# The first mixer's attention output projection in rounded products of split operands, with GpSimd doing the conv branch's gate and residual

**Trace summary.** The page is one execution under the profiler, slowest core; times in us unless marked ns, Lnnn a source line. Parts: engine busy times, 40 slices in busy tenths (PEclk is TensorE's granted clock), DMA queues, the critical chain, the costliest instruction groups (busy, mean ns, idle before and its releaser), DMA issues.

```text
span 1396.9 us, 20076 instructions
## 1 busy us (share of the span) xinstructions
PE 1375.9 (98%) x6962; PEld 1138.2 (81%) x6962; DVE 1243.3 (89%) x1351; ACT 1020.6 (73%) x1300; POOL 82.8 (6%) x156
## 2 busy tenths in 40 slices
PE   8999999999999999999999999999999999999996
PEld 5866999997967888888888888888888888888885
DVE  7796888877999988999998898989889899999998
ACT  3464444454567888888888888888898888888884
POOL 1000000000015730000000000000000000001000
PEclk9999999999999999999999999999999999999998
DMA  9997797976765999999999999999999999999970
GB/s 369 406 404 282 286 366 294 366 279 250 262 251 202 406 414 382 388 377 378 386 377 381 375 386 376 374 392 375 379 383 384 372 360 397 366 379 391 413 300 33
DMA packets 206038, 486.92 MB, mean 349 GB/s; under 512 B 6003, under 2 KB 30739, under 8 KB 205983
## 3 DMA queue, kind: packets, MB, share of 16 engines
q1 hardware_dynamic: 200272, 470.30, 89.3%
q10 hardware_dynamic: 3550, 8.03, 1.5%
q0 software_dynamic: 2160, 7.87, 1.4%
HBM read 475.70 MB, written 10.49 MB: 348 GB/s over the span
## 4 chain that ended last, share of the span: by engine, by line
PE 92%; DVE 4%; ACT 1%; DMA 1%; issue 1%; ACTq 0%; POOL 0%; SPq 0%; DVEq 0%
PE ps L2115 27%; PE ps L2117 27%; PE ps L2116 27%; PE ps L2311 2%; PE ps L2135 2%; PE ps L2503 2%; PE ps L2327 1%; PE ps L2263 1%; DVE ada_acc L1305 1%; DMA raw<-in_w_ada_dram 1%; DVE cv L1519 0%; PE ps L2451 0%; PE ps L2043 0%; ACTq L962 0%; PE ps L2041 0%
## 5 line engine op out<-in xcount | busy, mean ns | idle before, releaser
L1709 DVE TENSOR_TENSOR low<-raw,w_hi 128x1024 fp32r<-128x1024 f32 x448 | 530.9, 1222 | 26.1 <-ACT w_hi L1063 17.6
L1063 ACT ACTIVATE w_hi<-raw 128x1024 fp32r<-128x1024 f32 x448 | 470.6, 1062 | 83.8 <-PE ps L2117 78.7
L2116 PE MATMUL ps<-low,h_hi 128*128 128x512 f32 x896 | 348.8, 389 | 0.0
L2115 PE MATMUL ps<-w_hi,h_lo 128*128 128x512 f32 x672 | 266.5, 397 | 0.7 <-DVE low L1709 0.7
L2117 PE MATMUL ps<-w_hi,h_hi 128*128 128x512 f32 x672 | 262.2, 390 | 0.0
L2116 PEld LDWEIGHTS ps<-low,h_hi 128*128 128x128 f32 x896 | 168.4, 188 | 33.8
L2116 PE MATMUL ps<-low,hid_hi 128*128 128x512 f32 x448 | 174.4, 389 | 0.0
L1709 DVE TENSOR_TENSOR low<-raw,e_hi 128x1024 fp32r<-128x1024 f32 x112 | 137.0, 1223 | 19.5 <-ACT e_hi L1063 19.4
L2117 PEld LDWEIGHTS ps<-w_hi,h_hi 128*128 128x128 f32 x672 | 126.1, 188 | 27.1
L2115 PEld LDWEIGHTS ps<-w_hi,h_lo 128*128 128x128 f32 x672 | 126.2, 188 | 25.8 <-DVE low L1709 1.1
L1709 DVE TENSOR_TENSOR low<-raw,hx_lo 128x1024 fp32r<-128x1024 f32 x112 | 136.9, 1222 | 3.7
(11 more groups left out here) (457 smaller groups left out, 2323.1 us busy)
## 6 DMA issues: line engine op xcount, KB each, us to landing
raw<-in_moe_w_gate_dram SPq DMA_DIRECT2D x56, 2048.0 KB, 9.6
raw<-in_moe_w_up_dram SPq DMA_DIRECT2D x56, 2048.0 KB, 9.9
raw<-in_moe_w_down_dram SPq DMA_DIRECT2D x56, 2048.0 KB, 9.4
raw<-in_w_ada_dram SPq DMA_DIRECT2D x20, 2048.0 KB, 12.0
raw<-in_ffn_w_gate_dram SPq DMA_DIRECT2D x11, 1024.0 KB, 8.2
raw<-in_ffn_w_up_dram SPq DMA_DIRECT2D x11, 1024.0 KB, 10.7
raw<-in_ffn_w_down_dram SPq DMA_DIRECT2D x11, 1024.0 KB, 7.1
raw<-in_w_ada_dram SPq DMA_DIRECT2D x16, 512.0 KB, 10.2
```

Source lines behind the costliest of these rows:

```text
L1063: act.activation(e_hi[k % ERING], raw[moe_slot(m)][:, (k % 4) * UNIT:(k % 4 + 1) * UNIT], ACT.Copy).then_inc(unit_hi, 1)
L1709: dve.tensor_tensor(low[moe_slot(m)][:, part], raw[moe_slot(m)][:, part], e_hi[k % ERING].bitcast(F32), ALU.subtract).then_inc(unit_lo, 1)
L2115: pe.matmul(o, x_lo, hi, start=first, stop=False, skip_group_check=True)
L2116: pe.matmul(o, x_hi, lo, start=False, stop=False, skip_group_check=True)
```

**Timings so far.**

| what | value |
|---|---|
| median of 3 runs | 1398.63 us (1397.47 to 1398.94) |
| the profiled execution's own time | 1398.62 us |
| its span in the trace | 1396.9 us |
| TensorE products busy | 1375.9 us (98%) |
| VectorE busy | 1243.3 us (89%) |
| ScalarE busy | 1020.6 us (73%) |
| GpSimd busy | 82.8 us (6%) |
| share of the chain that ended last: TensorE, VectorE | 92%, 4% |

**Task.**

```python
def hybrid_mixer(h, cos, sin, w_in, q_norm_g, kv_norm_g, w_uq, w_ukv, conv_w, mix_norm_g, w_o):
    ...
    attn = causal_mla_attention(q_nope, q_rope, k_nope, k_rope, v)      # (1, 256, 512)
    conv = gate_b * causal_short_conv(gate_c * u, conv_w)               # (1, 256, 512)
    y = jnp.concatenate([rms_norm(attn, mix_norm_g[:D_ATTN]),
                         rms_norm(conv, mix_norm_g[D_ATTN:])], axis=-1)
    return y @ w_o                                                      # (1024, 1024)

for l in range(DEPTH):
    ...
    h = x * (1 + scale1) + shift1
    y = hybrid_mixer(h, ...)
    x = layer_norm(DEEPNORM_ALPHA * x + gate1 * y, ln1_g[l], ln1_b[l])
```

**Modification.** In the first layer the attention rows are split into a high and a low part (`a_hi` by ScalarE, `a_lo` by VectorE), and so is the weight's attention half (`oa_hi`, `oa_lo`, four units of 1024 columns). The projection is done by `three`, the first token tile's two halves together. GpSimd multiplies x by ALPHA in place, and multiplies the conv rows by the gate and adds the scaled x (`conv_part`); the second tile's in two halves. VectorE multiplies the attention rows by their factor and the gate into a buffer of its own and adds them. Two pairs of semaphores are joined, which shifts some counts.

```diff
+Y_FIRST = 3
...
+        a_hi = hx_lo1
+        a_lo = cv_lo[:, :, :].rearrange("p c t -> p (c t)")[:, 0:CC * T].rearrange("p (c t) -> p c t", c=CC)
+        oa_hi = [b[:, :, :].rearrange("p c t -> p (c t)") for b in (hx_hi0, hx_lo0, hx_hi1)] + [w_mix[:, 2, :]]
...
+        att_first = kr_t[:, :, :].rearrange("p c t -> p (c t)")
...
                 pool.tensor_tensor(sq[:, 0, :], sq[:, 0, :], sq[:, 1, :], ALU.add).then_inc(conv_folded, 1)
+
+                def conv_part(t, cols):
+                    link(pool.tensor_tensor(yv[:, t, cols], yv[:, t, cols], gate1[:, cols], ALU.mult))
+                    pool.tensor_tensor(yv[:, t, cols], yv[:, t, cols], x_sb[:, t, cols], ALU.add).then_inc(y_final, 1)
+
+                if l == 0:
+                    for t in range(TT):
+                        ins = pool.tensor_scalar(x_sb[:, t, :], x_sb[:, t, :], ALPHA, None, ALU.mult)
+                    link(ins)
+                    pool.wait_ge(bank7_free, bank7(("ada", 0, 2, 1)) + 1)
+                    pool.wait_ge(yc_ready, 1)
+                    conv_part(0, slice(0, D))
                 for b in range(2):
                     pool.wait_ge(attn_sq, 2 * l + b + 1)
                     ins = pool.tensor_tensor(sq[:, 2 * b, :], sq[:, 2 * b, :], sq[:, 2 * b + 1, :], ALU.add)
                     link(ins)
                 pool.tensor_tensor(sq[:, 0, :], sq[:, 0, :], sq[:, 2, :], ALU.add).then_inc(attn_folded, 1)
+                if l == 0:
+                    for half in range(2):
+                        pool.wait_ge(yc_ready, 2 + half)
+                        conv_part(1, slice(half * 512, (half + 1) * 512))
...
-                if l == 0:
+
+                def oa_unit(c):
+                    if c == 0:
+                        wait_load(act, ("oa", 0))
+                    act.activation(oa_hi[c], slot_of(("oa", 0))[:, c * UNIT:(c + 1) * UNIT], ACT.Copy).then_inc(out_hi_ready, 1)
+
+                if l == 0:
+                    oa_unit(0)
                     drain_ada(0, 3, 0)
+                    oa_unit(1)
                 act.wait_ge(yc_mm, 3 * l + 2)
                 conv_rows(1, 0, 3).then_inc(yc_ready, 1)
                 if l == 0:
...
                     act.activation(sq[:, 2 * b:2 * b + 2, :], ps[:, b, :].rearrange("p (h q) -> p h q", h=2),
                                    ACT.Square).then_inc(attn_sq, 1)
+                    if l == 0:
+                        act.wait_ge(conv_sq, 1)
+                        for h in (2 * b, 2 * b + 1):
+                            e = act.activation(a_hi[:, h, :], ps[:, b, (h % 2) * T:(h % 2 + 1) * T], ACT.Copy,
+                                               scale=prm_col(l, "mix_norm_g", h))
+                        e.then_inc(attn_hi, 1)
...
+                else:
+                    oa_unit(2)
                 act.wait_ge(yc_mm, 3 * l + 3)
                 conv_rows(1, 1, 6).then_inc(yc_ready, 1)
+                if l == 0:
+                    oa_unit(3)
...
                 if l == 0:
-                    dve.wait_ge(conv_sq, l + 1)
+
+                    def oa_low(c):
+                        cols = slice(c * UNIT, (c + 1) * UNIT)
+                        dve.wait_ge(out_hi_ready, c + 1)
+                        dve.tensor_tensor(low_of(("oa", 0))[:, cols], slot_of(("oa", 0))[:, cols], oa_hi[c].bitcast(F32),
+                                          ALU.subtract).then_inc(out_lo_ready, 1)
+
+                    oa_low(0)
+                    oa_low(1)
                     for h in range(HEADS):
                         if h % 2 == 0:
-                            dve.wait_ge(attn_sq, 2 * l + h // 2 + 1)
-                        ins = dve.tensor_scalar(a_t[:, h, :], ps[:, h // 2, (h % 2) * T:(h % 2 + 1) * T],
-                                                prm_col(l, "mix_norm_g", h), None, ALU.mult)
+                            dve.wait_ge(attn_hi, h // 2 + 1)
+                        ins = dve.scalar_tensor_tensor(a_lo[:, h, :], ps[:, h // 2, (h % 2) * T:(h % 2 + 1) * T],
+                                                       prm_col(l, "mix_norm_g", h), a_hi[:, h, :].bitcast(F32),
+                                                       ALU.mult, ALU.subtract)
                     ins.then_inc(attn_scaled, 1)
+                    oa_low(2)
+                    oa_low(3)
...
                     if l == 0:
-                        dve.wait_ge(yc_ready, 3 * l + (1, 3)[t])
-                        link(dve.scalar_tensor_tensor(yv[:, t, cols], ps[:, (4, 2)[t] + half, :], grr[:, 1, t:t + 1],
-                                                      yv[:, t, cols], ALU.mult, ALU.add))
-                        link(dve.tensor_tensor(yv[:, t, cols], yv[:, t, cols], gate1[:, cols], ALU.mult))
-                        link(dve.scalar_tensor_tensor(yv[:, t, cols], x_sb[:, t, cols], ALPHA, yv[:, t, cols], ALU.mult, ALU.add))
+                        link(dve.scalar_tensor_tensor(att_first[:, :], ps[:, (4, 2)[t] + half, :], grr[:, 1, t:t + 1],
+                                                      gate1[:, cols], ALU.mult, ALU.mult))
+                        dve.wait_ge(y_final, (1, 2 + half)[t])
+                        link(dve.tensor_tensor(yv[:, t, cols], yv[:, t, cols], att_first[:, :], ALU.add))
...
                 pe.wait_ge(attn_scaled, l + 1)
                 wait_load(pe, ("oa", l))
                 oa = slot_of(("oa", l)).rearrange("p (c n) -> p c n", c=4)
+                if l == 0:
+                    oa_lo = low_of(("oa", 0)).rearrange("p (c n) -> p c n", c=4)
+                    for n, (t, halves) in enumerate(((0, (0, 1)), (1, (0,)), (1, (1,)))):
+                        if n == 2:
+                            pe.wait_ge(yc_ready, 2)
+                        for c in range(4):
+                            if n == 2 and c == 2:
+                                turn_input(1, 0)
+                            if n == 0:
+                                pe.wait_ge(out_lo_ready, c + 1)
+                            for half in halves:
+                                cols, tok = slice(half * 512, (half + 1) * 512), slice(t * P, (t + 1) * P)
+                                m = three(ps[:, (4, 2)[t] + half, :], a_hi[:, c, tok], a_lo[:, c, tok], oa_hi[c][:, cols],
+                                          oa_lo[:, c, cols], c == 0, c == 3)
+                                if c == 3:
+                                    m.then_inc(ya_mm, 1)
+                        if n < 2:
+                            ada(0, 4, n)
+                    return
```

More of the change, by code:

```diff
@@ L342, in trunk @@
         tap_ready = sem("tap_ready")
-        oc_hi_ready, oc_lo_ready, conv_lo = sem("oc_hi_ready"), sem("oc_lo_ready"), sem("conv_lo")
+        out_hi_ready, out_lo_ready, conv_lo = sem("out_hi_ready"), sem("out_lo_ready"), sem("conv_lo")
         const_order, consts = sem("const_order"), sem("consts")
@@ L357, in trunk @@
         qn_mm, kn_mm, qr_mm, v_mm = sem("qn_mm"), sem("kn_mm"), sem("qr_mm"), sem("v_mm")
-        qn_ready, kn_ready, qr_ready, v_ready = (sem("qn_ready"), sem("kn_ready"), sem("qr_ready"),
+        qk_ready, attn_hi, qr_ready, v_ready = (sem("qk_ready"), sem("attn_hi"), sem("qr_ready"),
                                                  sem("v_ready"))
@@ L894, in oc_unit @@
                         act.wait_ge(bank7_full, bank7(("ada", l, 4, 1)) + 1)
-                    act.activation(oc_hi[c], slot_of(("oc", l))[:, c * UNIT:(c + 1) * UNIT], ACT.Copy).then_inc(oc_hi_ready, 1)
+                    act.activation(oc_hi[c], slot_of(("oc", l))[:, c * UNIT:(c + 1) * UNIT], ACT.Copy).then_inc(out_hi_ready, 1)
                 def halve(b):
@@ L975, in mixer @@
                 act.activation(qn_t[:, :, :].rearrange("p c t -> p (c t)"), ps[:, 2:4, :].rearrange("p b n -> p (b n)"),
-                               ACT.Copy).then_inc(qn_ready, 1)
+                               ACT.Copy).then_inc(qk_ready, 1)
                 if l == 0:
@@ L982, in mixer @@
                 act.activation(kn_t[:, :, :].rearrange("p c t -> p (c t)"), ps[:, 4:6, :].rearrange("p b n -> p (b n)"),
-                               ACT.Copy).then_inc(kn_ready, 1)
+                               ACT.Copy).then_inc(qk_ready, 1)
                 if l == 1:
@@ L1149, in _ @@
             drain_ada(1, 5, 0)
-            act.wait_ge(y_final, 2 * TT + 1)
+            act.wait_ge(y_final, Y_FIRST + 2 * TT + 1)
             act.activation(yv[:, 0, :], yv[:, 0, :], ACT.Identity, scale=rstd[:, 0:1], bias=shift_x[:, :]).then_inc(xn_ready, 1)
@@ L1493, in oc_low @@
                     cols = slice(c * UNIT, (c + 1) * UNIT)
-                    dve.wait_ge(oc_hi_ready, c + 1)
+                    dve.wait_ge(out_hi_ready, 4 + c + 1)
                     dve.tensor_tensor(low_of(("oc", l))[:, cols], slot_of(("oc", l))[:, cols], oc_hi[c].bitcast(F32),
-                                      ALU.subtract).then_inc(oc_lo_ready, 1)
+                                      ALU.subtract).then_inc(out_lo_ready, 1)
                 if l == 1:
```

(15 more changed lines are left out.)

**After the run.** Change in run time: +0.53%.

The changed kernel takes 1405.97 us (median of 6 runs, 1404.10 to 1409.36); the kernel before takes 1399.43 us (median of 6, 1397.47 to 1401.03) with the runs made beside it. The ratio is 1.0053, 95% interval 1.0041 to 1.0064: slower by 0.53%, about 7.4 us (5.7 to 9.0); the two medians differ by 6.5 us.

A forecast was written before the change was run, and what follows sets the result against it. The prediction took TensorE to set the time where the change acts. About 0 us won after the start, a start delayed 2 to 5 us and perhaps another microsecond on the softmax summed to +3 us: 1401.8 us (1396.3 to 1405.5).

The forecast's parts named there:

- The direction and the mechanism: Ahead of the projection, GpSimd and VectorE operations on SBUF hold each other up; +3 us, slower by over 0.2% at 0.50.
- the size of the delayed start: At the projection's start, two GpSimd operations of about 2.4 us fall into VectorE's sums and delay it by 2 to 5 us.
- TensorE's pace: In the projection, three rounded products of 512 columns take 0.69 us at 0.23 us each, against 0.86 us per old product.
- TensorE's spared time: In the projection TensorE is spared 2.7 us, but about 0 us are won after the start; the input's turn stays.
- The charge on the softmax: GpSimd's operations on x, beside the softmax, may cost it another microsecond.

**Why the kernel became slower, and where the prediction was wrong.**

**The main cause.** GpSimd's elementwise work on the conv branch blocks VectorE's instructions with two SBUF inputs, just ahead of the attention output projection, where the split had used up VectorE's slack. Four sums of weight rows took VectorE 9.72 us instead of 5.31, and the low parts of the first two weight units 3.84 instead of about 2.4, so TensorE stood still for 4.25 us and started the projection 5.55 us late, counted from its sum of the conv branch's squares; a fall of the clock behind the stand added 1.3 us. With GpSimd's work given back to VectorE and the split products kept, the kernel took 1.0009 times the time before (0.9999 to 1.0019) instead of 1.0053.

**Neither part costs much by itself.** VectorE's last work for the start ended 17.4 us behind the conv branch's squares in the kernel before, and TensorE was ready at 19.65. The split alone moved that end to 19.3 us: no delay of the start. GpSimd's work alone moved it to 21.4 us: the start came 1.8 us late, and the kernel took 1.0012 times the time before. Both together moved it to 25.2 us. The delays of VectorE's end are 2.0 and 4.0 us for the parts and 7.8 us for both. That is 1.8 us over their sum: the split's own low parts are held up as well (3.84 us instead of 2.97 with the split alone), and 0.8 us of waiting for ScalarE that VectorE had in the kernel before can be filled only once. The slack of 2.3 us ahead of TensorE is likewise spent only once.

**The direction and the mechanism were right.** The forecast, 1401.8 us (1396.3 to 1405.5), said that GpSimd and VectorE would hold each other up and that the kernel would be slower. The measured change is about 7.4 us where 3 were forecast, and the measured 1405.97 us lie above the range.

**The step that failed is the size of the delayed start.** The prediction put it at 2 to 5 us and summed to 3 in all; it measured 5.55. It charged the hold-up to the sums, with two operations of an estimated 2.4 us each, which would be 4.8 us if VectorE waits for the whole of both. The first two sums did lose 3.8 us to them. But the last two sums lost another 0.6 us to GpSimd's folds of the attention squares behind them. The two low parts behind the sums also read two SBUF tiles, lost 1.5 us to a fold and to the second token tile's gate, and were written down at their undisturbed 2.36 us. With the 0.46 us that the sums began later, this makes 6.4 us; 0.8 of it was slack, as VectorE undisturbed would have been done that much ahead of TensorE. The rows that the prediction went by showed the full wait already: in the second layer of the kernel before, a VectorE product and sum of 1024 columns ran from 401.31 to 402.96 us beside a GpSimd operation that ended at 401.88, so it ended 1.08 us, about one undisturbed length, behind it; the prediction read it as 1.65 us instead of 1.33. Where one of the two waited here, it waited until the other's instruction had ended; the count of such instructions ahead of the start was the number to work out.

**A term was missing: the clock.** The prediction took TensorE's pace as given, and put nothing for it. Behind a stand of 4.25 us the granted clock was 0.52 for 3.4 us, and the products came every 0.43 us instead of 0.23. The way from the projection's start to that of the feed-forward layer became 16.91 us; without the stand, with GpSimd's work on VectorE, it was 15.39.

**That TensorE's spared time would not arrive was right.** The prediction said that of 2.7 us about nothing would be won behind the start, since ScalarE's drain of a later part of the conditioning vectors (`ada`) and its preset come ahead of the standard deviation that the normalisation needs. With GpSimd's work given back to VectorE, the way is 15.39 us for 15.57 before: 0.2 us won, and TensorE waits 2.27 us for the normalisation behind that very chain. That it is the order of the `ada` parts, and no other work on ScalarE, was read from the chain and not tried by moving them.

**The charge on the softmax was small.** The prediction allowed a microsecond for the scaling of x beside the softmax. VectorE's scaling of the first scores took 1.57 us instead of 0.87, and the sums began 0.46 us later behind the squares than before (9.98 for 9.52 us).

**What to carry to other kernels.**

Work moved to an idle engine is not free where it shares a path with the engine that it is to relieve: count the instructions of both that meet ahead of the next wait, and charge each meeting a whole instruction of the other. That is the dear end, as one sum beside GpSimd's scaling of x lost nothing. Look for the slack of each engine at that wait first; two changes that are each nearly free can be dear together, because the slack is spent once. Moving such work later in the same busy stretch moves the hold-up with it: with the first tile's gate put behind GpSimd's fold of the attention squares, the kernel still took 1.0030 times the time before. What these rows suggest, and no run here tried, is to put it where the other engine reads PSUM or rests.

**What the runs showed of the hardware.**

- GpSimd took 2.35 us for a product of two 1024-column fp32 tiles. Beside it, a VectorE instruction with two SBUF inputs took 3.10 us instead of 1.27, ending 1.1 us behind GpSimd's end. One with a PSUM and an SBUF input was not slowed: 0.75 us for 512 columns beside GpSimd's add and 0.75 without, in the kernel with GpSimd's work alone.
- Not every overlap cost something: beside GpSimd's scaling of one 1024-column tile by a constant (2.79 us), a VectorE sum with two SBUF inputs took its undisturbed 1.27 us, in all four kernels with that scaling. Why stays open.
- A wait of TensorE can cost more than its length: behind 4.25 us the clock was 0.52 for 3.4 us. The same wait of 2.27 us ahead of the turn was followed by a clock of 1.00 in the changed kernel and with GpSimd's work on VectorE, but of 0.61 where four extra products had filled the 4.25 us, and of 0.53 where GpSimd's first gate had been moved behind its fold of the squares. What told these apart stays open.
